# A row scaling folded into the turning product, and the first input tiles loaded ahead of the constants

## The diff under test

Tile t is no longer multiplied by its factors. Instead VectorE multiplies the 128 x 128 identity by them into one of the two slots of `VN`, and TensorE turns the unscaled tile by an ordinary fp32 matmul with that diagonal matrix in place of the identity. Before slot t % 2 is written again, VectorE waits until tile t-2 has been turned. Separately, the first four tiles of x are loaded first of all, ahead of the constants; the masks, which belong to the same count of 192 that all engines wait for, are loaded after the first weights.

```diff
--- before.py
+++ after.py
@@ -311,8 +311,8 @@
                         .then_inc(N.sem["xa" if first == 0 else "xb"], 16)
 
 
+            load_x(0, 0)
             sp.dma_start(cst[:], a["consts"][:, 0:C_TRUNK]).then_inc(N.sem["const"], 16)
-            sp.dma_start(H["o"][:], a["masks"]).then_inc(N.sem["const"], 16)
             sp.dma_start(nw[:], a["norm_mix"]).then_inc(N.sem["const"], 16)
             sp.dma_start(onw[:], a["onorm"]).then_inc(N.sem["const"], 16)
             sp.dma_start(wab[:], a["w_ab"]).then_inc(N.sem["const"], 16)
@@ -327,7 +327,7 @@
                     .then_inc(S.sem["w"], 16)
 
             load(0, 0)
-            load_x(0, 0)
+            sp.dma_start(H["o"][:], a["masks"]).then_inc(N.sem["const"], 16)
             load_x(0, 4)
             with sp.Fori(0, NHALF) as half:
                 n = N.engine(sp, half)
@@ -672,7 +672,9 @@
                 for t_ in range(NC):
                     if t_ % 4 == 0:
                         rms(t_ // 4)
-                    n.done(V.tensor_scalar(X8[t_], X8[t_], ss[:, 5, t_:t_ + 1], None, ALU.mult), "xs")
+                    if t_ >= 2:
+                        n.wait("tr", 2 * t_ - 2)
+                    n.done(V.tensor_scalar(VN[:, t_ % 2, :], ident, ss[:, 5, t_:t_ + 1], None, ALU.mult), "xs")
                     if t_ >= 1:
                         for q in range(2):
                             ht_evac(n, V, hTf, nw, ps, t_ - 1, q)
@@ -989,8 +991,8 @@
                         if j >= 6:
                             n.wait("hTf", j - 5)
                         for k in range(4):
-                            last = nc.tensor.transpose(ps[j % 6][:, k * P:(k + 1) * P],
-                                                       X8[t_][:, (4 * q + k) * P:(4 * q + k + 1) * P], ident)
+                            last = mm(ps[j % 6][:, k * P:(k + 1) * P], X8[t_][:, (4 * q + k) * P:(4 * q + k + 1) * P],
+                                      VN[:, t_ % 2, :], start=True, stop=True)
                         n.done(last, "tr")
                     if t_:
                         gates(t_ - 1)
```

## The computation

```python
def rmsnorm(x, w):
    xf = x.astype(jnp.float32)
    y = xf * lax.rsqrt(jnp.mean(xf * xf, axis=-1, keepdims=True) + NORM_EPS)
    return (y * w.astype(jnp.float32)).astype(x.dtype)
...
    for l in range(DEPTH):
        hn = rmsnorm(h, norm_mix_w[l])
        proj = hn @ w_in[l]
        hq, hf, hi, hg, gqkv, gz, ga, gb = jnp.split(proj, offsets, axis=-1)
...
    return rmsnorm(h, final_norm_w)
```

## Where the time went without the edit

| | before |
| --- | --- |
| median of three runs | 2260.29 us |
| profiled execution, its own time | 2259.86 us |
| its span | 2258.2 us |
| TensorE matmul busy | 2018.2 us (89%), 16028 instructions |
| VectorE busy | 1478.9 us (65%) |
| ScalarE busy | 1106.5 us (49%) |
| mean granted TensorE clock | 0.954 of full speed |

### Profiler output for the unedited kernel

How to read it: one execution, slowest core, us unless ns; L and a number is a source line. 1 busy time by engine, 2 the same in 40 slices (tenths; PEclk the granted TensorE clock), 3 DMA queues, 4 the chain that set the end, 5 groups by cost and what they waited for, 6 DMA issues and landing times. The chain is left out here.

```text
span 2258.2 us, 46671 instructions
## 1 busy us (share of the span) xinstructions
PE 2018.2 (89%) x16028; PEld 1594.0 (71%) x16028; DVE 1478.9 (65%) x2593; ACT 1106.5 (49%) x1831; POOL 369.9 (16%) x364
## 2 busy tenths in 40 slices
PE   5999999999799999999985999659999999999930
PEld 4878888787678888878864888547777767667620
DVE  5665747567457476675843777757777676766747
ACT  5454545354545453545543333126666555656536
POOL 0202103020021030201100000013433222222200
PEclk9999999999899999999997999769999999999975
DMA  3202011120210110202106444259999999999958
GB/s 108 66 21 66 29 57 38 31 65 28 96 48 30 57 38 30 66 23 64 38 20 209 149 149 149 88 228 348 364 364 356 366 365 349 361 357 346 335 230 366
DMA packets 104847, 366.90 MB, mean 162 GB/s; under 512 B 18640, under 2 KB 43408, under 8 KB 80144
## 3 DMA queue, kind: packets, MB, share of 16 engines
q1 hardware_dynamic: 77072, 297.85, 36.5%
q0 software_dynamic: 20736, 41.99, 4.8%
q10 hardware_dynamic: 6912, 25.17, 2.8%
HBM read 331.34 MB, written 67.14 MB: 176 GB/s over the span
## 5 line engine op out<-in xcount | busy, mean ns | idle before, releaser
L969 PE MATMUL ps<-hT_hi,W_hi 128*128 128x512 f32 x1024 | 427.1, 417 | 0.0
L971 PE MATMUL ps<-hT_hi,W_lo 128*128 128x512 f32 x1024 | 401.8, 392 | 0.0
L970 PE MATMUL ps<-hT_lo,W_hi 128*128 128x512 f32 x1024 | 401.1, 392 | 0.0
L1868 DVE TENSOR_TENSOR e_w_lo<-e_wgu,e_w_hi 128x1024 fp32r<-128x1024 f32 x192 | 229.3, 1222 | 147.3 <-ACT e_w_hi L1814 141.2
L1814 ACT ACTIVATE e_w_hi<-e_wgu 128x1024 fp32r<-128x1024 f32 x192 | 196.6, 1055 | 197.4 <-DMA e_wgu<-in_w_up 139.2
L1931 PE MATMUL e_gu<-e_w_hi,e_x_hi 128*128 128x512 f32 x512 | 227.9, 445 | 9.1 <-DVE e_x_lo L1875 9.1
L971 PEld LDWEIGHTS ps<-hT_hi,W_lo 128*128 128x128 f32 x1024 | 193.0, 189 | 41.7
L969 PEld LDWEIGHTS ps<-hT_hi,W_hi 128*128 128x128 f32 x1024 | 193.7, 189 | 38.4 <-issue 3.5
L970 PEld LDWEIGHTS ps<-hT_lo,W_hi 128*128 128x128 f32 x1024 | 193.8, 189 | 35.2 <-issue 3.4
L1933 PE MATMUL e_gu<-e_w_hi,e_x_lo 128*128 128x512 f32 x512 | 202.6, 396 | 0.0
L1932 PE MATMUL e_gu<-e_w_lo,e_x_hi 128*128 128x512 f32 x512 | 201.6, 394 | 0.0
(11 more groups left out here) (373 smaller groups left out, 3851.4 us busy)
## 6 DMA issues: line engine op xcount, KB each, us to landing
e_wgu<-in_w_gate SPq DMA_DIRECT2D x48, 1024.0 KB, 9.2
e_wgu<-in_w_up SPq DMA_DIRECT2D x48, 1024.0 KB, 21.3
e_wd<-in_w_down SPq DMA_DIRECT2D x48, 1024.0 KB, 15.9
W<-in_w_proj SPq DMA_DIRECT2D x65, 512.0 KB, 3.6
k_wgu<-in_w_gate SPq DMA_DIRECT2D x16, 1024.0 KB, 8.7
k_wgu<-in_w_up SPq DMA_DIRECT2D x16, 1024.0 KB, 20.9
k_wd<-in_w_down SPq DMA_DIRECT2D x16, 1024.0 KB, 15.6
c_y<-tmp_y SPq DMA_DIRECT2D x16, 1024.0 KB, 15.3
```

The costliest lines, as they stand in the source:

```text
L969: mm(out, l_hi, r_hi, start=(k == 0), stop=False)
L970: mm(out, l_hi, r_lo, start=False, stop=False)
L971: return mm(out, l_lo, r_hi, start=False, stop=(k == KD - 1))
L1868: V.tensor_tensor(by_gate(part_of(w_lo, q)), raw_part(i, q), by_gate(part_of(w_hi, q)).bitcast(F32), ALU.subtract).then_inc(E["wlo"], 1)
```

## Timing with the edit

New time over old: 1.0049, so close to no change.

The changed kernel takes 2271.24 us (median of six runs, 2268.27 to 2273.97) against 2260.66 us for the kernel before beside it (2258.04 to 2265.49): 10.6 us more, a ratio of 1.0049 with a 95% interval of 1.0039 to 1.006, which is 9 to 14 us. The profiled execution spans 2272.1 us.

A forecast was written before the change was run, and what follows sets the result against it. TensorE, at about 3.9 us a tile, was taken to bound the stage at each half's head; +6 us in the first half, +2 to +3 in the second and almost nothing from the loads gave 2269 us, 2264 to 2273 (8 in 10).

The forecast's parts named there:

- a tile's turning: Head of each half, TensorE: a tile's turning grows from 1.0 to about 2.0 us, a tile needs about 3.9 us.
- TensorE bounds the stage, and VectorE's saving has nowhere to go: Head of each half, first turning to last small products: TensorE alone bounds it at 3.9 us a tile; VectorE's saving off path.
- the slow pace of the first two tiles: Head of each half: first two tiles turned at the low clock, sixteen instructions about 3.4 us, adding 1.5 to 2 us.
- the second half would lose less: Head of the second half: slack there is filled by the longer turning, +2 to +3 us against +6 in the first half.
- the sum 33 - 30.6 - 0.55: Second half: new stretch 33 us, less 30.6 us before, less 0.55 us for the earlier start, put at +2 to +3.
- The first turning 0.55 us sooner for the shorter scaling: Head of each half: VectorE's scaling falls from 0.75 to 0.2 us ahead of the first turning, so it starts 0.55 us sooner.
- The loads give almost nothing: Kernel start: x arrives sooner but constants, first weights and masks end behind it; first squares near 15.4 us.
- The strongest way to the other side: Stage at the head of each half: diagonal product at the identity turn's pace, squares 1 us sooner, about 2256 us.

## Review

### Why the direction was right and one term was not

**The main cause of the 10.6 us is TensorE's second instruction per turned block.** A 128 x 128 block was turned against the identity in one instruction; an ordinary fp32 matmul with a diagonal matrix is two. With the diagonal product alone the kernel took 2266.93 us, and with the same diagonal matrices written but the blocks turned in one instruction it took 2256.15 us; the kernel before took 2258.94 us on that chip. So the second instruction costs 10.8 us, VectorE's shorter scaling gives 2.8 us of it back, and the move of the loads adds some 2 us. The prediction had read this from rows of the kernel before, where eight fp32 products show sixteen instructions, and had put a tile's turning at about 2.0 us and a tile at 3.9 us. Measured are 2.05 and 3.83 us.

In the glossary of the Trainium skill's page TensorE: Matmul & The Clock Gate (Terms), a transpose mode of weight loads and matmuls is called four times faster for fp32. By that, the eight ordinary products would have come to some 4 us a tile, an estimate; the trace shows two instructions for one and 2.05 for 1.09 us, so here the turn by the identity is ahead by a factor of two.

**TensorE bounds the stage, and VectorE's saving has nowhere to go: right.** With the diagonal product alone TensorE waited for nothing between 26 and 54 us and VectorE waited 9.4 us for it. The prediction put the stage at 33 us in either half; it is 33.1 and 33.3 us in the changed kernel, against 26.2 and 30.6 us before. Two small errors cancel in that 33: eight tiles at the measured 3.83 us are 30.6 us and not 31, and the slow pace of the first two tiles costs 2.5 us and not 1.5 to 2, as their turnings take 3.79 and 2.97 us where 3.4 had been put for each. In the second half the granted clock is 0.50 of full speed from 615 to 620 us, over these turnings; in the first half it reads 1.00 although they take as long, so that there the low clock is argued and not shown. The prediction also said that the second half would lose less, since it had slack: there TensorE had stood idle for 2.8 us ahead of its fourth tile, which waited for VectorE behind ScalarE, and that idle time is filled now. With the diagonal product alone 1.1 us of it was left, in a stage of 33.0 us. As recorded, the sum 33 - 30.6 - 0.55 was put at 2 to 3 us and comes to 1.85; measured are 2.6 - 0.5, so 2.1 us. The first turning before, given as 22.05 us, is at 22.11: at 22.05 the scaling ends.

**The first turning 0.55 us sooner for the shorter scaling: right within a tenth of a microsecond.** From the start of the last step of the factors to the first turning it was 22.11 - 21.11 = 1.00 us and is 25.56 - 25.02 = 0.54 us.

**The loads give almost nothing: wrong by 4 us at the first squares.** The prediction had the first squares near 15.4 us, and they begin at 19.49 us (15.58 before). It had seen that constants, first weights and masks would stand behind x and that ScalarE rounds the first weights before it squares, and mis-sized when the last of them lands: the work behind the last arrival takes 2.8 us, so squares at 15.4 us needed everything by 12.6 us, and the last arrival is at 16.67. In both orders the same loads have to be there before the first square, some 3860 KB (four tiles of x, the table of constants, the small constants, the first weights, the masks), and before the change the last of them had landed at 15.58 us. Putting x first could change which one is last, and hardly when. The views of the first 40 us of DMA traffic show it, one figure per microsecond in GB/s, first before, then after:

```profile
GB/s 0 35 220 405 396 248 8 61 197 397 385 422 418 422 422 410 410 414 410 369 8 0 0 0 0 0 0 0 0 0 0 0 0 0 25 0 0 0 8 0
```

```profile
GB/s 0 0 209 348 414 401 430 428 428 217 7 20 201 404 418 414 426 414 418 336 119 4 0 0 0 0 0 0 0 0 0 0 0 0 0 0 0 16 0 0
...
cst<-in_consts SPq DMA_DIRECT2D x1, 723.0 KB, 7.4
...
W<-in_w_proj SPq DMA_DIRECT2D x1, 512.0 KB, 7.1
h_o<-in_masks SPq DMA_DIRECT2D x1, 512.0 KB, 7.9
PT<-in_conv_w SPq DMA_DIRECT2D x4, 6.0 KB, 6.3
```

The last four rows give the size in KB and the microseconds from issue to landing. Before, the small constants trickled at 8 to 61 GB/s in the seventh and eighth microsecond. After, x and the large table of constants fill the queue at some 400 GB/s first, the small ones pass in the eleventh and twelfth microsecond at 7 to 20 GB/s, and only then do the weights (issued at 8.28 us) and the masks (8.76 us) move; the masks land 7.9 us after their issue, at 16.67 us, 1.1 us later than the last arrival before. A hole of two microseconds is in both rows, so it isn't what the change added. In the Trainium skill's page DMA: Bandwidth & Descriptors (Queues, rings and completion order) each DMA engine takes the descriptors of a ring in their order; the trace agrees: the small `PT` needs 6.3 us from issue to landing behind x, and 2.7 us without x ahead of it.

The larger part is the work behind the last arrival. Before, ScalarE did everything that hangs on the constants and the first weights (the two exponentials, `W_hi`, a table load) while it waited for x, and still stood idle for 2.83 us. Two rows of the kernel before:

```profile
10.39 1.06 ACT L429 ACTIVATE W_hi<-W 128x1024 fp32r<-128x1024 f32 x1 [1.02 <-DMA W<-in_w_proj]
...
11.46 1.28 ACT L432 ACT_TABLE_LOAD   x1
```

Now x is long there and the masks come last, so 2.8 us of that work (16.67 to 19.49) lie between the last arrival and the first squares. Together 1.1 and 2.8 us are the 3.9 us. With the loads alone the squares begin at 19.37 us and the first stage ends 3.9 us later than before; the whole kernel was 2.2 us slower, from nothing to 4.5 us by its interval. With x first but the masks left in their old place the squares begin at 18.45 us, so the place of x is most of it. What the loads cost of the 10.6 us isn't resolved better than that: by the timed runs some 2 us.

**The total.** The prediction was 2269 us, 8.7 us above the time before. The sum of the parts that the two profiled executions show is larger: 3.9 us at the start, 6.9 - 0.5 us in the first stage and 2.6 - 0.5 us in the second make 12.4 us, of the 13.9 us between their spans (2272.1 and 2258.2), and the interval of the timed runs is 9 to 14 us. Two single executions are a weak measure of the whole: after the start of the last head, in code that is the same, they took between 1198.3 and 1207.1 us in the traces taken. The forecast lay close to the median of 10.6 us although the delay of the loads was missing from it, and that closeness is in part luck: the diagonal product alone, which is what it had priced, gave 8 us.

The strongest way to the other side had been named as a diagonal product at the pace of the identity turn, with 2256 us, 4 us less than before, of which 1 us for earlier squares. Its condition doesn't hold. Its price can be read from the kernel with the diagonal matrices written and the turning put back to one instruction, with the loads as before: 2256.15 us, which is 2 to 7 us less than the kernel before beside it. The squares would have come later and not sooner, so that the two figures are alike is chance.

### What to carry to other kernels

Before a scaling is folded into a transpose, count the instructions: in the trace of an fp32 kernel a turn by the identity was one per 128 x 128 block and a product two, so the fold can pay only where TensorE has a spare microsecond per tile of 128 x 1024. And before an input is moved to the front of a load queue, add up the bytes that must be there before the first work in either order, and look at which arrival comes last and at what serial work hangs behind it: the work that used to hide in the wait for x can come to stand after the wait for the constants.

### What was not expected of the hardware

Ten small loads, some 70 KB in all, stand for about two microseconds in which the queue moved 7 to 20 GB/s instead of 400. In the changed kernel a large load behind them waited for that: the first weights were issued at 8.28 us and the rate rose to 201 GB/s only from 12 us. Before, there was such a hole too (8 to 61 GB/s), but there the first weights were issued only at 6.77 us and the rate rose from 8 us, as soon after the issue as for the first load of all (issued at 0.92 us, 220 GB/s from 2 us). So that hole is at least in part the time it took to issue the small loads (1.83 to 6.72 us), and no run separates the two.

The low level of TensorE's clock (granted 0.50 of full speed from 63 to 68 us after, that is 1.2 of 2.4 GHz; 0.63 us for a 128 x 512 product where it is 0.39 us at the high level) at the start of the first head's projection lasted from 53.3 to 56.1 us before and from 63.7 to 68.7 us after. The two timelines show the last of it:

```profile
55.63 0.63 PE L971 MATMUL ps<-hT_hi,W_lo 128*128 128x512 f32 x1
...
56.06 0.48 PE L969 MATMUL ps<-hT_hi,W_hi 128*128 128x512 f32 x1
...
56.38 0.40 PE L970 MATMUL ps<-hT_lo,W_hi 128*128 128x512 f32 x1
```

```profile
68.12 0.63 PE L972 MATMUL ps<-hT_lo,W_hi 128*128 128x512 f32 x1
68.55 0.52 PE L973 MATMUL ps<-hT_hi,W_lo 128*128 128x512 f32 x1
68.91 0.40 PE L971 MATMUL ps<-hT_hi,W_hi 128*128 128x512 f32 x1
```

Before this stretch TensorE had been busy with small products and idle in turn in both, and the first head took 1.1 us longer after (141.8 instead of 140.7 us). In the kernel whose first stage was shorter, with the turning in one instruction, the first head took 141.5 us as well, and in the kernel with x first, the masks in their old place and the old turning 141.4 us (stretch from 57.4 to 61.4 us), so the longer stretch is not tied to the diagonal product. What decides its length stays open; no run varied it alone.
